# PSUM banks of two merges and of attention's projections in a hybrid decoder layer

### Which function is being tuned?

```python
def _mixer(u, ...):
    hg_q, hg_f, hg_i, hg_og, att, gate_hg, gate_att = jnp.split(u @ w_in, points, axis=-1)
    y_hg = _hgrn2(hg_q, hg_f, hg_i, hg_og, lower_bound, hg_out_norm)          # (B,S,512)
    qkv = att.reshape(B, S, N_ATT_GROUPS, 3, ATT_HEADS, ATT_HEAD_DIM)
    for g, (window, dilation) in enumerate(ATT_GROUPS):   # (128,1), (512,4), (2048,16)
        o, lse = _dilated_group(qkv[:, :, g, 0], qkv[:, :, g, 1], qkv[:, :, g, 2], window, dilation, ...)
    wts = jax.nn.softmax(jnp.stack(lses), axis=0)
    y_att = jnp.einsum('gbshe,gbsh->bshe', jnp.stack(outs), wts).reshape(B, S, ATT_WIDTH)
    merged = (jax.nn.sigmoid(gate_hg) * (y_hg @ w_branch_hg)
              + jax.nn.sigmoid(gate_att) * (y_att @ w_branch_att))
    return merged @ w_out

def reference(x, ...):
    h = h + 0.5 * _swiglu(_rmsnorm(h, ffn1_norm), ...)
    h = h + _mixer(_rmsnorm(h, mix_norm), ...)
    h = h + 0.5 * _swiglu(_rmsnorm(h, ffn2_norm), ...)
    return _rmsnorm(h, final_norm)
```

### What does the change do?

The first merge uses bank 0 for gates and bank 1 for branches (before: gates in 0 and 1, branches in 2). Once HGRN2 is placed, attention's projections and the transposes of v go alternately to banks 2 and 3 (before: 3 alone). The event "at_projdone" that the code asks for is reported nowhere, so the two banks stay in use to the end. The second merge starts when the first is placed, and waits for the end of attention only behind its first gate.

```diff
         def at_proj():
             yield "at_ready"
-            B = 3
-            bbf = banks[B].bitcast(BF16)
+            cntb = {"n": 0}
+
+            def nextb():
+                cntb["n"] += 1
+                return (3, 2)[cntb["n"] % 2] if "hg_done" in P.events and "at_projdone" not in P.events else 3
+
...
                     for tt in range(4):
+                        B = nextb()
                         for half in range(2):
...
                 for u4 in range(4):
+                    B = nextb()
+                    bbf = banks[B].bitcast(BF16)
                     for q4 in range(4):
...
         def merge_part(which):
-            yield ("hg_done", "at_done")[which]
-            yield ("m_first", "m0_done")[which]
+            yield ("hg_done", "m0_done")[which]
...
-            gbs, bbs = (((0, 1), (2, 2)), ((0, 1), (2, 3)))[which]
+            gbs, bbs = (((0, 0), (1, 1)), ((0, 1), (2, 3)))[which]
...
                         yield None
+                    if which == 1 and n == 1:
+                        yield "at_done"
                     for c in range(4):
...
-        P.events.add("m_first")
```

### Where does the old version spend its time?

One profiled execution on the slowest core, in us unless ns is written; L12 is line 12 of the kernel. 1 busy time (PEld: TensorE's weight loads), 2 busy tenths in 40 slices (PEclk: granted clock), 3 DMA queues, 4 the chain that ended last, 5 costly groups with the idle time before them and its releaser, 6 DMA issues.

```text
span 1967.3 us, 25534 instructions; the slowest of 8 cores (1963.5 to 1967.3 us)
## 1 busy us (share of the span) xinstructions
PE 1730.2 (88%) x8484; PEld 762.0 (39%) x8484; DVE 772.6 (39%) x1238; ACT 624.2 (32%) x1036; POOL 148.7 (8%) x297
## 2 busy tenths in 40 slices
PE   3999999998877888879989967679988999999985
PEld 0444444443333344334434423334433444444432
DVE  2313323323454666744534523435442132142244
ACT  4210010012244655664464454432332101101132
POOL 1000000010012222210000000000001000000000
PEclk9999999999999999999999988879998999999998
DMA  9121321354210010121212102263004203203113
GB/s 238 27 50 22 49 39 27 49 80 98 86 59 11 1 22 1 23 38 30 41 28 38 33 11 38 43 187 54 11 1 75 43 11 59 43 11 60 22 43 128
DMA packets 27774, 95.15 MB, mean 48 GB/s; under 512 B 3200, under 2 KB 3328, under 8 KB 24832
## 3 DMA queue, kind: packets, MB, share of 16 engines
q0 software_dynamic: 22032, 56.80, 18.0%
q1 hardware_dynamic: 5616, 36.73, 5.3%
HBM read 133.52 MB, written 16.78 MB: 76 GB/s over the span
## 4 chain that ended last, share of the span: by engine, by line
PE 74%; ACT 9%; DVE 7%; issue 5%; DMA 3%; POOL 0%; SPq 0%; DVEq 0%; ACTq 0%; POOLq 0%
PE bank L322 73%; DMA s_hT<-xT 2%; ACT s_fin L328 2%; DVE s_xnT L334 1%; DVE s_hT L334 1%; ACT s_T L328 1%; ACT L328 1%; PE bank L325 1%; DVE s_yatt L331 1%; DVE s_tmp L331 1%; ACT s_lnv L328 1%; DVE s_T L582 1%; DMA s_wm<-wmB 1%; DVE s_acc L331 1%; ACT s_pT L328 1%
## 5 line engine op out<-in xcount | busy, mean ns | idle before, releaser
L322 PE MATMUL bank<-s_xnT,s_wgu 128*128 128x512 bf16 x2816 | 618.9, 381 | 7.8 <-DVE s_xnT L334 6.2
L322 PEld LDWEIGHTS bank<-s_xnT,s_wgu 128*128 128x128 bf16 x2816 | 275.9, 98 | 347.3 <-issue 20.0
L322 PE MATMUL bank<-s_xnT,s_watt 128*128 128x512 bf16 x1152 | 294.5, 390 | 61.5 <-ACT s_kR L328 29.6
L322 PE MATMUL bank<-s_actT,s_wd 128*128 128x512 bf16 x1408 | 324.3, 387 | 21.8 <-DVE s_hT L334 21.8
L328 ACT ACTIVATE s_sg<-bank 128x512 f32<-128x512 f32 x176 | 105.1, 597 | 679.9 <-PE bank L322 679.9
L331 DVE TENSOR_TENSOR s_actT<-s_sg,bank 128x512 bf16<-128x512 f32 x176 | 121.0, 688 | 472.5 <-PE bank L322 465.9
L334 DVE SCALAR_TENSOR_TENSOR s_hT<-bank,s_hT 128x512 f32<-128x512 f32 x224 | 154.0, 691 | 235.4 <-PE bank L322 235.4
L322 PEld LDWEIGHTS bank<-s_actT,s_wd 128*128 128x128 bf16 x1408 | 139.3, 99 | 189.9 <-issue 37.6
L322 PEld LDWEIGHTS bank<-s_xnT,s_watt 128*128 128x128 bf16 x1152 | 102.7, 99 | 200.7 <-issue 108.7
L331 DVE TENSOR_TENSOR s_tmp<-bank,s_bias 128x512 f32<-128x512 f32 (+1 forms) x200 | 104.9, 553 | 101.0 <-PE bank L322 71.3
L328 ACT ACTIVATE s_sq<-s_hT 128x512 bf16<-128x512 f32 x128 | 78.5, 625 | 199.6 <-DVE s_hT L334 163.9
(11 more groups left out here) (79 smaller groups left out, 1144.7 us busy)
## 6 DMA issues: line engine op xcount, KB each, us to landing
s_wgu<-wgu POOLq DMA_DIRECT2D x44, 512.0 KB, 6.1
s_wd<-wd POOLq DMA_DIRECT2D x44, 256.0 KB, 9.9
s_watt<-watt POOLq DMA_DIRECT2D x36, 256.0 KB, 3.9
hsp<-s_hT SPq DMA_DIRECT2D x4, 2048.0 KB, 6.7
s_hT<-hsp SPq DMA_DIRECT2D x4, 2048.0 KB, 21.1
outT<-s_hT SPq DMA_DIRECT2D x8, 1024.0 KB, 3.9
s_hT<-xT SPq DMA_DIRECT2D x6, 1024.0 KB, 31.7
s_whg<-whg POOLq DMA_DIRECT2D x8, 512.0 KB, 20.0
```

The lines of the kernel that those rows point to most:

```text
L322: P.op("pe", lambda h: h.matmul(out, lhsT=lhsT, rhs=rhs, start=start, stop=stop, skip_group_check=skip), reads, writes, mm_ns(n))
```

### What were the times without the change?

| | |
|---|---|
| time, median of 3 runs | 1970.01 us |
| the profiled execution, its own time | 1969.07 us |
| its span on the slowest core (all cores: 1963.5 to 1967.3) | 1967.3 us |
| TensorE busy, share of the span | 1730.2 us, 88% |
| VectorE / ScalarE / GpSimd busy | 772.6 / 624.2 / 148.7 us |
| granted TensorE clock, mean of the cores | 0.966 to 0.970 |
| first merge's matmuls | 868 to 1145 us |
| last projection matmul of attention | 1254 us |
| second merge's matmuls | from 1272.7 us |

### Faster or slower?

The edit saved 3.0% of the run time.

The changed kernel takes 1909.6 us against 1970.0 us before. The ratio is 0.970 (95% interval 0.965 to 0.975), a gain of 60 us. In some executions of either kernel some cores run at a lower clock; times and ratios here leave these out, but for one of 1929.9 us that stays among the changed kernel's four and widens its interval.

A forecast was written before the change was run, and what follows sets the result against it. From the end of HGRN2 to the second merge, TensorE's in-order queue and what holds it up were taken as the bound. Terms 25 + 12 + 6 + 5 - 4 = 44 us gave 1926 us, range 1902 to 1952.

The forecast's parts named there:

- Late pauses: Between 1146 and 1276 us, behind the first merge: waits for copies out of the single projection bank go, 25 us.
- the clock: Between 1146 and 1276 us: TensorE's granted clock rises as the pauses go, 6 us counted of 12 at stake.
- Early pauses: Between 868 and 1146 us, where the first merge runs among attention: half of TensorE's 23 us idle goes, 12 us.
- The gap at the end: At the 8.02 us wait for attention's last outputs: the first merge's tail and one second-merge gate fill 5 us.
- One gate bank in the first merge: In the first merge: each gate waits for the tanh before it, four branch matmuls between, a loss of 4 us.
- The way to no gain: Projections crowd the first merge out of attention, its 32 tiles expose 27 us, ScalarE delays score matmuls: about 1980 us.

### Why the gain came, and came larger than predicted

The main cause of the measured outcome: attention's projections no longer stop TensorE's in-order queue at every copy out of their bank. Before, TensorE waited 56.3 us for such copies between 868 and 1276 us, after it waits 4.1 us. With the second bank alone taken back, the kernel takes 1969.8 us again, all 60 us gone. The forecast was 44 us (1926 us, range 1902 to 1952); the direction and the main mechanism, a second bank that lets the next group run during the copy, were right, the size was too small by 16 us. The terms for the stretch behind the first merge came out; those for the stretch of the merge and for the end did not, and that the time lies in the range owes nothing to them.

- **Late pauses (forecast 25 us, and 6 us for the clock): right.** With the second bank only behind the first merge, the kernel took 1936 us, 34 us less than before. Between the first merge's end and the second merge's first branch matmuls, TensorE was idle for 14.6 us in place of 39.9, which is the forecast's 25 us, and busy for 79.4 us in place of 90.1. The granted clock rose from 0.87 to 0.92 over this stretch; attention's last short matmuls keep a low one (0.57 before, 0.62 here). TensorE was busy at the lower clock for 9.9 us in place of 25.7, which by an estimate is worth 8 us, against 6 forecast. The rest of the shorter busy time is of the size of the ends of groups, which no longer lie bare in a pause: 23 gaps fewer, 0.16 us each. The wait for attention's last outputs took 2.4 us of it back.
- **Early pauses (forecast 12 us, half of the 23 us idle): wrong in its mechanism.** With two banks for the projections, one for the gates, and the order unchanged, the stretch of the first merge took 276 us against 278. Waits for copies fell from some 23 to 6 us, and 15.4 us of waits for the first merge's tanh came in their place. Behind these stands ScalarE's queue: among attention's divisions it loads tables before and behind a gate, twice 1.28 us, and with the loads taken away the waits for gates in the changed kernel fell from 13.6 to 0.9 us. For the copies of the kernel before, such loads are seen ahead of the longest wait (4.98 us); most of the others, at about 0.84 us, are the plain copy. Taking over a bank from the gates moves the wait from the projections to the gates.
- **What the sum lacked: the order.** The scheduler, seeing two banks, spreads the first merge over attention up to 1170 us, 41 us before the second merge's first branch matmuls; before it ended 131 us ahead of them. On one bank this order alone took 1951 us, 19 us less than before; on top of the late bank, bank and order during the merge brought 26 us, for which the forecast had 12 + 5 - 4 = 13 us (early pauses, tail and early gate, single gate bank). This is the mis-sized step. The forecast saw that the merge would slide later, but valued it only for the gap at the end.
- **The gap at the end (forecast 5 us from the merge's tail and the early gate): wrong.** The wait for attention's last outputs grew from 8.0 to 11.6 us. The first merge ends before it, and the early gate only moves 3.4 us of work out of it: with the second merge held back to the end of attention, the kernel took 1905.5 to 1907.7 us, the same in ratio. The new order also puts a table load of 1.28 us ahead of the last divisions, on which this wait hangs.
- **One gate bank in the first merge (forecast a loss of 4 us): its waits were undersized.** TensorE waits 13.6 us for tanh, and before it had no such wait in this stretch. The four branch matmuls between two gates (0.86 us) do not cover a gate with two table loads around it. With exp in place of tanh, which needs 16 table loads fewer, the kernel takes some 20 us less. That run takes away the loads and not the single bank, so what a second gate bank would give on top of the change was not measured. Beside a single projection bank it cost nothing that the time shows: the waits for gates were 7.6 us, and the kernel took 1969.8 us.
- **The way to no gain (merge crowded out, 27 us exposed):** did not come. The first merge slid by 25 us and kept its place between the projections.

Of the 58 us that go between the first merge's start and the fourth branch matmul of the second merge, 36 us are idle time (71.3 to 35.8 us) and 23 us busy time of the same matmuls (345.2 to 322.5 us). By estimates, some 11 us of the latter are the clock: TensorE was busy for 39.1 us at the lower of its two clocks before and for 17.6 us after, and a group of eight matmuls takes 3.62 us there in place of 1.89 us. Some 9 us are the ends of groups: there were 89 gaps before and 31 after, at 0.16 us each. The last 3 us stay open.

### What carries over to other kernels?

On an in-order queue, a single PSUM bank costs its copy at every group unless other work is placed between. Both a second bank and independent filler cover a copy, yet here their gains added up (35, 19, and 60 us together): before giving a bank to a stage, look where filler is already placed, and let the filler reach the part that has none. When a pause is priced from a timeline, measure from start to start; the listed idle time leaves out the end of the last matmul, which otherwise lies under the next group (here 1.0 us for a listed 0.84 us). When a wait is removed, look at the queue that served it: here ScalarE's table loads stood ahead of the longest wait for a copy, and then ahead of the gates.

### What did the runs show of the hardware that was not expected?

- Two functions from different table sets taken in turn cost ScalarE 2 x 1.28 us for each step; here the kernel took some 20 us less without 16 such loads, on an engine that is busy for only 33% of the span. That the loads by themselves sum to 20.5 us is not shown to be more than chance: of the 20 us, 12.7 us are TensorE's shorter waits for gates, and the rest are shorter waits for copies and shorter busy time.
- In attention's last short matmuls and the three branch matmuls behind them, between 1198 and 1214 us of the changed kernel, TensorE is busy for 9.0 of 16 us and its granted clock is 0.60; the group of eight matmuls after the 11.63 us wait that follows takes 3.62 us against 1.89 us, so it ran at 1.2 GHz, the lower of the two levels. The Trainium skill ("TensorE: Matmul & The Clock Gate", "Part 1: The HAM clock gate") calls throttled the default state that activity releases; the trace agrees, with 0.98 in the dense stretch before.
